# Between two stages: fewer weight splits ahead, two of them on GpSimd, rows turned by halves, and head norms that wait longer

## The chip, the cores and the metric

The kernel runs on one core of one Trainium2 chip. The metric is device time in microseconds (us) of that core. A core has TensorE (matrix products and transposes), VectorE, ScalarE and GpSimd, and SyncE, whose queue issues most DMAs. Each engine works through its own instruction list in order and waits on semaphores for the others.

## The reference, cut to what matters

Two transformer blocks over 256 tokens of width 1024, batch 1, all in fp32:

```
block 1 (16 meta tokens are put in front, only the 256 tokens are returned)
  h = h + 0.5 * swiglu(rms_norm(h))                      # 1024 -> 2 x 2816 -> 1024
  h = h + token_mixer(rms_norm(h))                       # two kinds of attention, gated, w_out
  h = h + 0.5 * swiglu(rms_norm(h))
block 2 (two layers; the mixer is gated MLP over tokens in layer 0, differential attention in layer 1)
  h = h + post_norm(mixer(pre_norm(h)))
  h = h + post_norm(squared_relu_mlp(pre_norm(h)))       # 1024 -> 4096 -> 1024
  h = h + post_norm((p @ w_proj) * sigmoid(pre_norm(h) @ w_gate + b))   # "ple"
```

In the token mixer, queries and keys of 8 heads (and the 2 key heads of the windowed kind) are normalised head by head before attention.

## The kernel before, in words

**Tiles.** The tokens lie in tiles of 128 rows: tile 0 and tile 1, and in block 1 a third of 16 meta rows (`META`). A stage is one weight matrix (or group) applied to all tiles. Its weights come as *pieces*: 256 rows by up to 512 columns, 512 KB, in the order of one list, `stream`, that runs through all stages.

**A piece's way.** SP loads it into one of 4 raw buffers (`load`, which waits until the piece four before it has been split). Products run in a reduced fp32 format, so each piece is *split* in two: ScalarE copies it to `w_hi` (L1602) and VectorE subtracts that from the raw piece to get `w_lo` (L1760). There are 6 slots for split pieces. A *product* (piece times tile) is two groups of three matmuls, hi x hi, hi x lo and lo x hi (L1491 to L1493). The operand `x_t` is split likewise, by `turn_split`: TensorE transposes a row tile (L1502), ScalarE copies out `x_t_hi` (L1608), VectorE subtracts for `x_t_lo` (L1764).

**The order of work** is written out by a planner in Python: it appends items to one list, and each engine's program is that list cut to its own items. `products` lists a stage's pieces: the first `lead` pieces for tile 0, then for tile 1, then the middle piece by piece, then the last `tail` pieces tile by tile (6 and 6 unless said). With `skew` (mix_out, gmlp_out, attn_out) tile 1 follows tile 0 by five pieces instead. When the last tile has used a piece, `release` frees its slot, and `advance` at once appends splits for all free slots, so that splits of the next stage are listed during the last products of this one. After every 512 columns of product a `tick` passes: `defer(fn, units)` puts work off by that many ticks, and fillers (`chores`: attention) are taken one or two per tick.

**A border between stages.** When a tile's last product of a stage is listed, its epilogue adds to the residual `h`. Where there is a post norm (block 2) that takes a chain: squares on ScalarE (L1621), times gain on VectorE (L1788), mean (L1770, L1773), a power on GpSimd (L2123), then per half row `h` plus the scaled part (L1792). `pre_norm` then makes the row for the next stage, half by half (L1778), and puts off, by 5 ticks, the turning of both halves and, right behind it, `find_scale` (the row's own squares and power, needed only in the next stage's epilogue).

**The mixer.** `head_norm` squares a tile's heads (L1653), sums on VectorE (L1831, L1833), takes the power on GpSimd (L2127), and two ticks later lists `scale_rows` on VectorE (L1837, L1840), which frees the bank of products; two ticks is also the wait of `by_head` for the meta rows' values. Its buffers come from `temps`, a ring of 4.

Of the kernel before, what the change touches and what calls it, by code (L numbers as in the profile page):

```python
# [16 lines left out]
P = 128  # L17
# [133 lines left out]
def plan(w):  # L151
# [46 lines left out]
    "split": ("act", "dve"), "product": ("pe",), "turn": ("pe", "act", "dve"), "lift": ("pe", "act"),  # L198
# [17 lines left out]
def two_blocks(nc, w, out):  # L216
# [85 lines left out]
    loads, splits, released = [], [], []  # L302

    def load_next():
        n = len(loads)
        b, j = stream[n]
        loads.append(add("load", slot=n % RAW_SLOTS, to=raw[:, n % RAW_SLOTS, :, 0:b.n], source=b.source(j)))

    def split_next():
        n = len(splits)  # L310
        b, j = stream[n]
        slot = n % SPLIT_SLOTS
        splits.append(add("split", source=raw[:, n % RAW_SLOTS, :, 0:b.n], hi=w_hi[:, slot, :, 0:b.n],
                          lo=w_lo[:, slot, :, 0:b.n],
                          freed=released[n - SPLIT_SLOTS] if n >= SPLIT_SLOTS else ()))
        if len(loads) < len(stream):
            load_next()

    def advance():
        while len(splits) < min(len(released) + SPLIT_SLOTS, len(stream)):  # L320
            split_next()

# [64 lines left out]
    def products(blocks, x, epilogue, lead=SPLIT_SLOTS, tail=SPLIT_SLOTS, skew=0):  # L387


        pieces = [(b, j) for b in blocks for j in range(b.pieces)]  # L390
        held = {}

        def go(b, j, t):
            if t not in b.tiles:
                return
            operand, k0 = x(b)
            freed = ()
            if (b, t) not in held:
# [13 lines left out]
            operand.free[t] = (item.on("pe"),)  # L412
            if t == b.tiles[-1]:
                release(item)
            if j == b.pieces - 1:
                epilogue(b, t, held.pop((b, t)), item.on("pe"))
            tick(b.n)

        if skew:
            for i in range(len(pieces) + skew):  # L420
                if i >= skew:
                    go(*pieces[i - skew], 1)
                if i < len(pieces):
                    go(*pieces[i], 0)
            return
        lead = min(lead, len(pieces))
        cut = max(lead, len(pieces) - tail)
        for t in ALL_TILES:
            for b, j in pieces[:lead]:
                go(b, j, t)  # L430
        for b, j in pieces[lead:cut]:
            for t in b.tiles:
                go(b, j, t)
        for t in ALL_TILES:
            for b, j in pieces[cut:]:
                go(b, j, t)

    def products_by_feature(blocks, epilogue):

        for b in blocks:  # L440
            held = [banks.take() for _ in range(b.n // P)]
            for j in range(b.pieces):
                slot = (b.at + j) % SPLIT_SLOTS
                ks = range(j * PIECE_K, (j + 1) * PIECE_K)
                for f, (bank, freed) in enumerate(held):
                    cols = slice(f * P, (f + 1) * P)
                    item = add("product", piece=b.at + j, bank_freed=freed if j == 0 else (), first=j == 0,
# [36 lines left out]
    def pre_norm(t, gain, units=5):  # L484

        n = ROWS[t]
        marks = []
        x_t.forget(t)
        for half in range(2):
            s = HALVES[half]  # L490
            ready = settle(t, half)
            marks.append(add("rows", to=row[t][0:n, s], rows=h[t][0:n, s], gain=gain.ap(n, half * COLS, COLS),
                             ready=(ready, gain.mark()), freed=row_free[t]).on("dve"))
        gain.done(marks[1])
        added = h_ready[t]

        def find_scale():
            r = stat()[0:n, :]
            sums = [square_sum(h[t][0:n, s], added[i]) for i, s in enumerate(HALVES)]
# [163 lines left out]
    add_half("ffn1", hid, lambda t: pre_norm(t, mix_pre))  # L663
# [22 lines left out]
    log_f = rsb("log_f", [P, 3, HEADS])  # L686
    log_f_sum = rsb("log_f_sum", [P, 2, HEADS])
# [20 lines left out]
    def meta_values(source, width, scale, ready, to, name):  # L708

        buf, freed = temps.take()  # L710
# [3 lines left out]
        def by_head():  # L714
# [11 lines left out]
            temps.give(buf, item.on("pe"))  # L726
# [5 lines left out]
    def head_norm(t, source, heads, gain_i, twice, ready, then):  # L732
# [3 lines left out]
        buf, freed = temps.take()  # L736
# [7 lines left out]
        def scale_rows():  # L744
# [10 lines left out]
            then(buf, ("head_read", item.n + 1), item.on("dve"))  # L755

        defer(scale_rows, 2)

    def store_turned(t, buf, c0, chunks, to, col0, scale, ready, mark):
        def turn_it():  # L760
# [5 lines left out]
            temps.give(buf, item.on("pe"))  # L766
# [288 lines left out]
    def mixer_out(b, t, bank, mark):  # L1055
        v = add("add_whole", to=h[t][:, b.c0:b.c0 + b.n], source=bank[:, :], ready=(mark,)).on("dve")
        banks.give(bank, v)
        if b.name[1] == 0:
            h_ready[t] = (v,)
        else:  # L1060
            h_ready[t] += (v,)
            pre_norm(t, ffn2_pre)
# [8 lines left out]
    glu("ffn2", region, lambda t: pre_norm(t, gmlp_pre))  # L1071
# [41 lines left out]
    def ple(i, then):  # L1113
# [21 lines left out]
        products(stages["ple", i], lambda b: (x_t if b.name[0] == "gate" else p_t, 0), gated, lead=5, tail=5)  # L1135
# [28 lines left out]
    def gmlp_in(b, t, bank, mark):  # L1164
# [37 lines left out]
        def gate_u():  # L1202
# [6 lines left out]
            def turn_it():  # L1209
# [14 lines left out]
                                                     lambda t: pre_norm(t, ffn_pre)), skew=SPLIT_SLOTS - 1)  # L1224
# [4 lines left out]
    mlp(0, region, lambda t: pre_norm(t, ple_pre))  # L1229
# [35 lines left out]
    ple(0, lambda t: pre_norm(t, attn_pre))  # L1265
# [123 lines left out]
    for t in TILES:  # L1389
# [5 lines left out]
                                                     lambda t: pre_norm(t, ffn_pre2)), skew=SPLIT_SLOTS - 1)  # L1395
# [4 lines left out]
    mlp(1, region, lambda t: pre_norm(t, ple_pre2))  # L1400
# [54 lines left out]
    def sync_program(sp):  # L1455
        on = Waits(sp)
        for it in order.items:
            if it.kind == "load":
                if it.n >= RAW_SLOTS:
                    on.wait_ge(signal["split.dve"], it.n - RAW_SLOTS + 1)  # L1460
# [21 lines left out]
    def tensor_program(pe):  # L1482
        on = Waits(pe)

        def product(it):
            on.wait_all(it.bank_freed)
            on.wait_ge(signal["split.dve"], it.piece + 1)
# [267 lines left out]
    def vector_program(dve):  # L1755
        on = Steps(dve, signal["dve_step"])

        def split(it):
            on.wait_ge(signal["split.act"], it.n + 1)
            dve.tensor_tensor(it.lo, it.source, it.hi.bitcast(F32), ALU.subtract).then_inc(signal["split.dve"], 1)  # L1760
# [331 lines left out]
    def gpsimd_program(pool):  # L2092
# [27 lines left out]

        def rsqrt(it):
# [20 lines left out]
        work = {"identity": identity, "masks": masks, "table_ones": table_ones, "fetch": fetch, "rsqrt": rsqrt,  # L2142
# [57 lines left out]
```

## Time and profile before

| | |
|---|---|
| median of 3 runs | 1367.25 us (1364.48 to 1370.09) |
| the profiled execution | 1365.06 us, of it a span of 1363.3 us from first to last instruction |
| TensorE matmuls | 95% of the span, mean granted clock 0.977 |
| VectorE, ScalarE, GpSimd | 58%, 48%, 5% of the span |
| splits on VectorE (L1760) | 396, 470.2 us, 1197 ns each |
| splits on ScalarE (L1602) | 396, 408.7 us, 1037 ns each |

A span is read as the time of one engine's list. The busy time of TensorE is a union of modelled matmuls, so what counts is where it waits and for whom. A granted clock of 1.00 is 2.4 GHz and 0.50 is 1.2 GHz; a value between is a mean over a stretch.

### The profile page before, as it was taken

To read this page: it belongs to the slowest core of one execution; us is meant where nothing else is said; L and a number is where in the kernel's file an instruction comes from. 1 tells how busy PE (TensorE), PEld (TensorE's weight loads), DVE (VectorE), ACT (ScalarE), POOL (GpSimd) and SP (SyncE) were. 2 spreads that over 40 slices of the span, in tenths; PEclk is the share of its full clock that TensorE was granted. 3 is DMA by queue.
4 is the path that set the end of the run, shared out by engine and by line. 5 is a ranking of instruction groups with operands and counts; after the bars stand their busy time and mean duration, and the time that the engine had idled before them with its cause. 6 is when DMAs were issued, how large, how long until landed. Compare 5 with 4: busy or idle time off the path is not lost.

```text
span 1363.3 us, 16513 instructions
## 1 busy us (share of the span) xinstructions
PE 1296.2 (95%) x6399; PEld 1040.2 (76%) x6399; DVE 785.0 (58%) x1191; ACT 652.0 (48%) x1015; POOL 64.8 (5%) x100
## 2 busy tenths in 40 slices
PE   6999999998899999999998999998899998999997
PEld 5999867666678788878787888886676677888875
DVE  5554442457656655445567665446766657655456
ACT  5444331445555454434465554445465545554443
POOL 2000000111100000000100000002000000000000
PEclk9999999999899999999999999999899989999998
DMA  8544543444234655456555554555552315536541
GB/s 272 186 155 155 170 155 93 147 153 127 85 98 155 199 187 185 139 170 216 181 185 190 194 172 168 194 189 155 187 172 90 124 47 199 186 134 218 191 157 60
DMA packets 112830, 219.42 MB, mean 161 GB/s; under 512 B 7282, under 2 KB 12418, under 8 KB 112624
## 3 DMA queue, kind: packets, MB, share of 16 engines
q1 hardware_dynamic: 111536, 215.67, 48.1%
q0 software_dynamic: 1216, 2.70, 1.1%
q8 instruction: 51, 0.84, 0.2%
q14 instruction: 27, 0.22, 0.0%
HBM read 217.26 MB, written 1.08 MB: 160 GB/s over the span
## 4 chain that ended last, share of the span: by engine, by line
PE 80%; DVE 9%; ACT 4%; issue 3%; DMA 2%; POOL 1%; DVEq 0%; SPq 0%; POOLq 0%; ACTq 0%
PE bank L1491 25%; PE bank L1493 24%; PE bank L1492 24%; DVE weights_lo L1760 3%; PE bank L1502 3%; ACT weights_hi L1602 2%; DMA weights_raw<-in_ple_w_gate 1%; DVE h L1792 1%; PE bank L1577 1%; DVE row L1778 1%; ACT prob L1672 1%; DMA w_s_rows<-in_a_w_s 1%; ACT squares L1621 1%; PE bank L1570 1%; DVE temp L1788 0%
## 5 line engine op out<-in xcount | busy, mean ns | idle before, releaser
L1760 DVE TENSOR_TENSOR weights_lo<-weights_raw,weights_hi 128x1024 fp32r<-128x1024 f32 (+1 forms) x396 | 470.2, 1197 | 401.0 <-ACT weights_hi L1602 399.6
L1602 ACT ACTIVATE weights_hi<-weights_raw 128x1024 fp32r<-128x1024 f32 (+1 forms) x396 | 408.7, 1037 | 410.6 <-PE bank L1493 359.0
L1491 PE MATMUL bank<-weights_hi,x_t_hi 128*128 128x512 f32 (+3 forms) x968 | 389.2, 402 | 17.4 <-DVE x_t_lo L1764 17.4
L1492 PE MATMUL bank<-weights_lo,x_t_hi 128*128 128x512 f32 (+3 forms) x968 | 380.4, 393 | 0.0
L1493 PE MATMUL bank<-weights_hi,x_t_lo 128*128 128x512 f32 (+3 forms) x968 | 379.5, 392 | 0.0
L1491 PEld LDWEIGHTS bank<-weights_hi,x_t_hi 128*128 128x128 f32 (+1 forms) x968 | 183.1, 189 | 65.3 <-issue 19.0
L1493 PEld LDWEIGHTS bank<-weights_hi,x_t_lo 128*128 128x128 f32 (+1 forms) x968 | 182.3, 188 | 42.6 <-issue 0.3
L1492 PEld LDWEIGHTS bank<-weights_lo,x_t_hi 128*128 128x128 f32 (+1 forms) x968 | 182.8, 189 | 37.5 <-issue 0.6
L1491 PE MATMUL bank<-x_t_hi,weights_hi 128*128 128x272 f32 x352 | 103.0, 293 | 2.0 <-DVE x_t_lo L1764 2.0
L1493 PE MATMUL bank<-x_t_hi,weights_lo 128*128 128x272 f32 x352 | 102.9, 292 | 0.0
L1492 PE MATMUL bank<-x_t_lo,weights_hi 128*128 128x272 f32 x352 | 102.3, 291 | 0.0
L1491 PE MATMUL bank<-weights_hi,mlp_hid_hi 128*128 128x512 f32 x256 | 101.7, 397 | 0.0
L1492 PE MATMUL bank<-weights_lo,mlp_hid_hi 128*128 128x512 f32 x256 | 101.2, 395 | 0.0
L1493 PE MATMUL bank<-weights_hi,mlp_hid_lo 128*128 128x512 f32 x256 | 101.2, 395 | 0.0
L1491 PE MATMUL bank<-weights_hi,ffn_hid_hi 128*128 128x512 f32 (+1 forms) x220 | 87.7, 399 | 0.4 <-DVE weights_lo L1760 0.4
L1493 PE MATMUL bank<-weights_hi,ffn_hid_lo 128*128 128x512 f32 (+1 forms) x220 | 87.4, 397 | 0.0
L1492 PE MATMUL bank<-weights_lo,ffn_hid_hi 128*128 128x512 f32 (+1 forms) x220 | 87.1, 396 | 0.0
L2123 POOL TENSOR_TENSOR stats<-stats,minus_half 128x1 f32<-128x1 f32 (+1 forms) x32 | 21.3, 667 | 1021.5 <-DVE stats L1773 1021.4
L1491 PEld LDWEIGHTS bank<-x_t_hi,weights_hi 128*128 128x128 f32 x352 | 67.3, 191 | 2.4 <-issue 2.4
L1492 PEld LDWEIGHTS bank<-x_t_lo,weights_hi 128*128 128x128 f32 x352 | 67.6, 192 | 0.0
L1493 PEld LDWEIGHTS bank<-x_t_hi,weights_lo 128*128 128x128 f32 x352 | 67.4, 192 | 0.0
L1493 PEld LDWEIGHTS bank<-weights_hi,mlp_hid_lo 128*128 128x128 f32 x256 | 48.1, 188 | 11.6
(270 smaller groups left out, 1199.0 us busy)
## 6 DMA issues: line engine op xcount, KB each, us to landing
weights_raw<-in_ffn_w_in SPq DMA_DIRECT2D x80, 512.0 KB, 4.1
weights_raw<-in_f_w_up SPq DMA_DIRECT2D x64, 512.0 KB, 3.7
weights_raw<-in_f_w_down SPq DMA_DIRECT2D x64, 512.0 KB, 4.3
weights_raw<-in_ffn_w_out SPq DMA_DIRECT2D x44, 512.0 KB, 4.4
weights_raw<-in_w_in SPq DMA_DIRECT2D x32, 512.0 KB, 3.6
weights_raw<-in_b_w_qkv SPq DMA_DIRECT2D x24, 512.0 KB, 4.6
weights_raw<-in_a_w_in SPq DMA_DIRECT2D x16, 512.0 KB, 4.4
weights_raw<-in_ple_w_gate SPq DMA_DIRECT2D x16, 512.0 KB, 4.6
```

Source lines behind the costliest of these rows:

```text
L1491: pe.matmul(it.to, sh, mh, start=it.first and i == 0, stop=False)
L1492: pe.matmul(it.to, sh, ml, start=False, stop=False)
L1493: last = pe.matmul(it.to, sl, mh, start=False, stop=it.last and end)
L1502: last = pe.transpose(to, rows, ident[0:n, 0:n])
L1570: pe.matmul(to1, q1, k1, start=True, stop=False)
L1577: last = pe.matmul(to, weights, values, start=first, stop=end)
L1602: act.activation(it.hi, it.source, ACT.Copy).then_inc(signal["split.act"], 1)
L1621: act.activation(it.junk, it.source, ACT.Square, accum_out=it.total).then_inc(signal["square.act"], 1)
L1672: act.activation(it.prob, it.prob, ACT.Exp, bias=it.neg, scale=-1.0, accum_out=it.total).then_inc(signal[f"{it.kind}.act"], 1)
L1760: dve.tensor_tensor(it.lo, it.source, it.hi.bitcast(F32), ALU.subtract).then_inc(signal["split.dve"], 1)
L1778: dve.tensor_tensor(it.to, it.rows, it.gain, ALU.mult).then_inc(signal["rows.dve"], 1)
L2123: pool.tensor_tensor(it.to, it.m, it.half, ALU.pow).then_inc(signal["rsqrt.pool"], 1)
```

## The change

- At a border (`stage_ends`, when tile 0's row is asked for) the next two splits are given to GpSimd (ScalarE still makes `w_hi`). Then splits are listed only up to two pieces past the product being listed, until `stage_begins` (with the last tile's `find_scale`) lifts this. `split` carries its own mark, so loads and products wait for the engine that made it.
- `pre_norm` turns the first half of a row after 3 ticks and the second after 4, and finds the scale after 5; tile 1's half rows are listed after 1 and 2 ticks. A next gain is loaded after the second turn.
- In the ple stages `lead` and `tail` are 4 and 6 instead of 5 and 5.
- `head_norm` lists `scale_rows` after 4 ticks for 8 heads (still 2 for the 2 key heads), and has two buffers more; the meta rows' values have buffers of their own.

```diff
     def split_next():
...
+        engine = "pool" if on_pool[0] else "dve"
+        split_count[engine] += 1
         splits.append(add("split", source=raw[:, n % RAW_SLOTS, :, 0:b.n], hi=w_hi[:, slot, :, 0:b.n],
-                          lo=w_lo[:, slot, :, 0:b.n],
+                          lo=w_lo[:, slot, :, 0:b.n], engine=engine, mark=(f"split.{engine}", split_count[engine]),
                           freed=released[n - SPLIT_SLOTS] if n >= SPLIT_SLOTS else ()))
+        if on_pool[0]:
+            on_pool[0] -= 1
...
     def advance():
         while len(splits) < min(len(released) + SPLIT_SLOTS, len(stream)):
+            if on_pool[0] == 0 and len(splits) >= begun[0] + 2:
+                break
             split_next()
+
+    def stage_ends():
+        on_pool[0] = 2
+
+    def stage_begins():
+        on_pool[0] = None
+        advance()
...
         def go(b, j, t):
...
+            begun[0] = max(begun[0], b.at + j + 1)
+            advance()
-            item = add("product", piece=b.at + j, bank_freed=freed, first=j == 0, last=j == b.pieces - 1,
+            item = add("product", split=splits[b.at + j].mark, bank_freed=freed, first=j == 0, last=j == b.pieces - 1,
...
-    def pre_norm(t, gain, units=5):
+    def pre_norm(t, gain, last):
...
+        if t == 0:
+            stage_ends()
...
+        def scaled_rows(half):
             s = HALVES[half]
             ready = settle(t, half)
+            marks[half] = add("rows", to=row[t][0:n, s], rows=h[t][0:n, s], gain=gain.ap(n, half * COLS, COLS),
+                              ready=(ready, gain.mark()), freed=row_free[t]).on("dve")
+
+        def turn_half(half):
+            item = turn_split(row[t][:, HALVES[half]], t, 4, x_t, 4 * half, marks[half])
+            if half:
+                row_free[t] = (item.on("pe"),)
+                gain.done(marks[1])
 
         def find_scale():
+            if t == last:
+                stage_begins()
...
-        defer(lambda: turn_row(t, marks), units)
-        defer(find_scale, 0)
+        if t == 1:
+            defer(lambda: scaled_rows(0), 1)
+            defer(lambda: scaled_rows(1), 2)
+        else:
+            scaled_rows(0)
+            scaled_rows(1)
+        defer(lambda: turn_half(0), 3)
+        defer(lambda: turn_half(1), 4)
+        defer(find_scale, 5)
...
+    more_temps = Ring([rsb(f"head_rows{i}", [P, COLS]) for i in range(2)])
+    meta_rows = [(rsb(f"{x}_meta", [N_META, n]), ()) for x, n in (("vb", KV_W), ("va", FOX_W))]
...
     def head_norm(t, source, heads, gain_i, twice, ready, then):
...
-        buf, freed = temps.take()
+        ring = more_temps if more_temps.free else temps
+        buf, freed = ring.take()
...
-        defer(scale_rows, 2)
+        defer(scale_rows, 4 if heads == HEADS else 2)
...
-        products(stages["ple", i], lambda b: (x_t if b.name[0] == "gate" else p_t, 0), gated, lead=5, tail=5)
+        products(stages["ple", i], lambda b: (x_t if b.name[0] == "gate" else p_t, 0), gated, lead=4, tail=6)
...
     def gpsimd_program(pool):
...
+        def split(it):
+            if it.engine == "pool":
+                on.wait_ge(signal["split.act"], it.n + 1)
+                pool.tensor_tensor(it.lo, it.source, it.hi.bitcast(F32), ALU.subtract).then_inc(signal["split.pool"], 1)
```

## Rows read from the trace of the kernel before

**Rows 1.** The page, busy time by engine: us, share of the span, instructions.

```profile
PE 1296.2 (95%) x6399; PEld 1040.2 (76%) x6399; DVE 785.0 (58%) x1191; ACT 652.0 (48%) x1015; POOL 64.8 (5%) x100
```

**Rows 2.** Waits of TensorE: for whom, us in total, times, longest.

```profile
PE bank L1491 <- DVE x_t_lo L1764: 19.4, 9, 5.1
...
PE bank L1502 <- DVE row L1778: 7.4, 7, 2.6
PE bank L1502 <- DVE prob L1931: 6.5, 4, 3.5
```

**Rows 3.** Stretches: length, busy us (instructions) PE, PEld, DVE, ACT, POOL; PEclk, DMA, GB/s.

```profile
460.80:478.96 18.16, 17.27 (x83) 13.98 (x82) 14.19 (x21) 11.79 (x19) 0.56 (x1) 1.00 0.72 228
655.46:674.04 18.58, 18.57 (x90) 15.02 (x88) 13.36 (x18) 12.05 (x19) 3.06 (x4) 1.00 0.61 193
733.56:757.06 23.50, 19.96 (x85) 16.00 (x83) 18.48 (x30) 12.49 (x25) 2.56 (x3) 0.85 0.58 200
926.13:949.42 23.29, 19.13 (x83) 14.98 (x82) 17.51 (x27) 13.41 (x22) 5.56 (x8) 0.93 0.55 189
963.35:990.79 27.44, 20.68 (x87) 15.95 (x86) 19.66 (x33) 13.53 (x26) 2.20 (x4) 0.88 0.49 166
1120.29:1142.66 22.37, 18.86 (x84) 15.14 (x82) 18.43 (x30) 12.33 (x24) 2.58 (x3) 0.92 0.61 205
...
344.90:355.60 10.70, 7.24 (x22) 5.22 (x23) 8.14 (x25) 3.83 (x11) 3.65 (x4) 0.68 0.17 51
```

**Rows 4.** Timeline of VectorE, gmlp_out to mlp 0: start us, us, instruction, [idle before].

```profile
737.34 0.69 DVE L1778 TENSOR_TENSOR row<-h,gains 128x512 f32<-128x512 f32 x1
...
738.73 0.69 DVE L1778 TENSOR_TENSOR row<-h,gains 128x512 f32<-128x512 f32 x1
739.34 1.22 DVE L1760 TENSOR_TENSOR weights_lo<-weights_raw,weights_hi 128x1024 fp32r<-128x1024 f32 x1
...
741.08 3.49 DVE L1760 TENSOR_TENSOR weights_lo<-weights_raw,weights_hi 128x1024 fp32r<-128x1024 f32 x3
744.48 1.28 DVE L1764 TENSOR_TENSOR x_t_lo<-bank,x_t_hi 128x512 fp32r<-128x512 f32 x2
```

**Rows 5.** Timeline of TensorE at the same border.

```profile
739.34 1.03 PE L1502 MATMUL bank<-identity,row 128*128 128x128 f32 x8
740.13 0.48 PE L1491 MATMUL bank<-weights_hi,x_t_hi 128*128 128x512 f32 x1
740.45 0.39 PE L1492 MATMUL bank<-weights_lo,x_t_hi 128*128 128x512 f32 x1
740.68 0.40 PE L1493 MATMUL bank<-weights_hi,x_t_lo 128*128 128x512 f32 x1
...
745.31 0.77 PE L1491 MATMUL bank<-weights_hi,x_t_hi 128*128 128x512 f32 x1 [3.54 <-DVE x_t_lo L1764]
```

**Rows 6.** Timeline of VectorE, mlp 0 to ple 0 and ple 0 to qkv.

```profile
929.47 0.69 DVE L1778 TENSOR_TENSOR row<-h,gains 128x512 f32<-128x512 f32 x1
...
964.61 0.69 DVE L1961 TENSOR_TENSOR row<-bank,temp 128x512 f32<-128x512 f32 x1 [0.77 <-ACT temp L1700]
...
968.55 0.69 DVE L1778 TENSOR_TENSOR row<-h,gains 128x512 f32<-128x512 f32 x1
```

**Rows 7.** GpSimd's instructions by line and form: count, busy us, mean ns, idle before.

```profile
L2140 POOL COPY prob_meta<-prob 128x32 f32<-128x32 f32 x16 | 5.4, 335 | 66.5 <-DVE prob L1931 66.5
...
L2107 POOL TENSOR_SCALAR_AFFINE_SELECT causal_neg_between_zeros<-causal_neg_between_zeros 128x128 f32<-128x128 f32 x1 | 0.3, 294 | 0.1
```

**Rows 8.** Timeline of GpSimd, gmlp_out to mlp 0.

```profile
746.15 1.46 POOL L2123 TENSOR_TENSOR stats<-stats,minus_half 128x1 f32<-128x1 f32 x1 [9.63 <-DVE stats L1773]
748.19 0.55 POOL L2123 TENSOR_TENSOR stats<-stats,minus_half 128x1 f32<-128x1 f32 x1 [0.58 <-DVE stats L1773]
```

**Rows 9.** Timeline of VectorE in the mixer.

```profile
346.15 0.69 DVE L1837 TENSOR_TENSOR temp<-bank,stats 128x512 f32<-128x512 f32 x1 [0.61 <-POOL stats L2127]
...
347.48 0.16 DVE L1928 RECIPROCAL stats<-stats 128x2 f32<-128x2 f32 x1
```

More of the change, by code:

```diff
@@ L197 @@
     "load": (), "gain": (), "fetch": (), "store": (), "region": (),
-    "split": ("act", "dve"), "product": ("pe",), "turn": ("pe", "act", "dve"), "lift": ("pe", "act"),
+    "split": ("act", "dve", "pool"), "product": ("pe",), "turn": ("pe", "act", "dve"), "lift": ("pe", "act"),
     "square": ("act",), "rsqrt": ("dve", "pool"), "rows": ("dve",), "rows_scaled": ("dve",), "gained": ("dve",),
@@ L302, in two_blocks @@
     loads, splits, released = [], [], []
+    begun, on_pool = [0], [None]
+    split_count = Counter()
     def load_next():
@@ L306, in load_next @@
         b, j = stream[n]
-        loads.append(add("load", slot=n % RAW_SLOTS, to=raw[:, n % RAW_SLOTS, :, 0:b.n], source=b.source(j)))
+        loads.append(add("load", slot=n % RAW_SLOTS, to=raw[:, n % RAW_SLOTS, :, 0:b.n], source=b.source(j),
+                         freed=(splits[n - RAW_SLOTS].mark,) if n >= RAW_SLOTS else ()))
     def split_next():
@@ L446, in products_by_feature @@
                     cols = slice(f * P, (f + 1) * P)
-                    item = add("product", piece=b.at + j, bank_freed=freed if j == 0 else (), first=j == 0,
+                    item = add("product", split=splits[b.at + j].mark, bank_freed=freed if j == 0 else (), first=j == 0,
                                last=j == b.pieces - 1, to=bank[:, 0:KEYS],
@@ L482, in turn_row @@
         row_free[t] = (item.on("pe"),)
-    def pre_norm(t, gain, units=5):
+    def pre_norm(t, gain, last):
         n = ROWS[t]
-        marks = []
+        marks = {}
         x_t.forget(t)
-        for half in range(2):
+        if t == 0:
+            stage_ends()
+        def scaled_rows(half):
             s = HALVES[half]
             ready = settle(t, half)
[L492 to L495, printed above, removed]
+            marks[half] = add("rows", to=row[t][0:n, s], rows=h[t][0:n, s], gain=gain.ap(n, half * COLS, COLS),
[5 more added lines that the diff above has]
+                gain.done(marks[1])
         def find_scale():
+            if t == last:
+                stage_begins()
             r = stat()[0:n, :]
-            sums = [square_sum(h[t][0:n, s], added[i]) for i, s in enumerate(HALVES)]
+            sums = [square_sum(h[t][0:n, s], h_ready[t][i]) for i, s in enumerate(HALVES)]
             p, x_t.mean[t] = rsqrt_of_halves(r, sums, EPS)
             x_t.scale[t] = (r, p)
-        defer(lambda: turn_row(t, marks), units)
-        defer(find_scale, 0)
+        if t == 1:
[7 more added lines that the diff above has]
+        defer(find_scale, 5)
     def pre_norm_whole(t, gain, units=0):
@@ L754, in scale_rows, with store_turned @@
                        ready=(p, m_hg[gain_i]))
-            then(buf, ("head_read", item.n + 1), item.on("dve"))
-        defer(scale_rows, 2)
-    def store_turned(t, buf, c0, chunks, to, col0, scale, ready, mark):
+            then((ring, buf), ("head_read", item.n + 1), item.on("dve"))
+        defer(scale_rows, 4 if heads == HEADS else 2)
+    def store_turned(t, rows, c0, chunks, to, col0, scale, ready, mark):
+        ring, buf = rows
         def turn_it():
@@ L1228, in two_blocks @@
     ple_pre = Gain(9, 2)
-    mlp(0, region, lambda t: pre_norm(t, ple_pre))
+    mlp(0, region, lambda t: pre_norm(t, ple_pre, 1))
     region.close()
@@ L1486, in product @@
             on.wait_all(it.bank_freed)
-            on.wait_ge(signal["split.dve"], it.piece + 1)
+            on.wait_all([it.split])
             for i in range(PIECE_K):
```

29 lines of the change are left out of this document (14 added, 15 removed).

## The prediction, made before the changed kernel ran

> **What bounds the kernel.** Read first the line of busy times [rows 1]: TensorE is busy 1296.2 of 1363.3 us, every other engine under 60% of the span. So TensorE sets the end, and only two things can be won: the 67 us in which it stands, and stretches at a low clock. The list of waits of TensorE says where it stands [rows 2]: 19.4 us in nine waits for `x_t_lo` (VectorE's half of the next stage's operand), 7.4 us in seven waits for `row`, 6.5 us in four for `prob`. The table by stretches [rows 3] then takes the borders between stages one by one, each from the end of tile 0's last product in one stage to tile 1's first in the next. In order: mix_out to ffn2, ffn2 to gmlp, gmlp to mlp 0, mlp 0 to ple 0, ple 0 to qkv, attn_out to mlp 1; mlp 1 to ple 1 repeats the fourth, and the last line is in the mixer.
>
> Lay one measure on these. A product is six matmuls that start 0.23 us apart [rows 5], 1.39 us. Turning a whole row holds the next matmul for 0.79 us (739.34 to 740.13, rows 5). The second line of rows 3 has 12 products and two turns: 12 x 1.39 + 1.58 = 18.26 of its 18.58 us, at full clock, so the measure fits. The rest is exposed time:
> - mix_out to ffn2, 11 products: 18.16 - 16.87 = 1.3 us; ffn2 to gmlp: 0.3.
> - gmlp to mlp 0, 11 products: 6.6; attn_out to mlp 1: 5.5.
> - mlp 0 to ple 0, 11: 6.4; mlp 1 to ple 1, its repetition, another 6.4.
> - ple 0 to qkv, 11 and a turn of p (half a row, 0.4): 27.44 - 17.27 = 10.2.
>
> Together 36.7 us. Those with a large sum also show a granted clock of 0.85 to 0.93, the others 1.00: the clock falls from 2.4 to 1.2 GHz behind the long stalls, and a stretch at 0.93 of 23.29 us gave away 1.6 us.
>
> Why TensorE waits shows in VectorE's order at gmlp to mlp 0 [rows 4]: tile 0's row is ready at 739.42, its turn starts at 739.34 and frees TensorE's output by 740.4, yet `x_t_lo` starts at 744.48, because splits of 1.16 to 1.22 us for the next stage stand ahead of it (three of them 741.08 to 744.57). TensorE stands 3.54 us [rows 5], then runs at half clock.
>
> **The change, part by part.** The measured run took 1365.06 us, its span and 1.8 us around it; the median of the runs shown is 1367.25, 2.2 above. I work against the first and carry the difference over.
>
> *Splits off VectorE, a gain.* From tile 0's end to the next stage's fifth tick only two splits are made ahead, both by GpSimd, then one per product. At gmlp to mlp 0 four VectorE splits (one at 739.34, three from 741.08, 4.7 us) leave the way of `x_t_lo`. It would follow its row by the turn and ScalarE's copy, some 2 us, and so come well before the five remaining products end. That stall of TensorE goes at all five post-norm borders. ScalarE no longer stops in a split whose weights have not been loaded, so tile 1's chain starts at once.
>
> *Turns at ticks 3 and 4 instead of 5, a loss.* What is late next is the row itself. The turn of the first half is queued in TensorE after two more products, 2.78 us after tile 0's end. The row's chain is not shortened: at gmlp the first half is ready at 738.03 [rows 4], 4.47 us after 733.56; at mlp 0 at 930.16, 4.03 us after 926.13 [rows 6]. TensorE, in order, stands 1.7 and 1.25 us there with ready products behind it, and as much again at tile 1. At ple 0 the chain from the gating (964.61) to the first half (969.24) is 4.6 us [rows 6]; begun at tile 0's end it gives 1.9 us per tile. The second half arrives one product later, in time. Where there is no post norm (ffn1, mix_out, ffn2) a row needs an add and a multiplication of about 0.7 us each, under 2.78: no stall.
>
> *Splits as wanted, a small loss.* For tile 1 VectorE now has one split between its two half rows where the stage before ended with six products a tile, and one per 1.39 us after it, together with the `x_t_lo`. I count 0.7 us at the second turn and 0.7 at the fourth product there, 0.5 at borders with staggered tiles, 0.4 at the plain ones. With cover gone altogether, each of three such splits costs 1.2 us: 3.6 per border.
>
> Sum after the change: staggered post-norm borders 2 x (1.7 + 1.7 + 0.5) = 7.8 for 12.1 before; mlp to ple 2 x (2.5 + 1.4) = 7.8 for 12.8; ple to qkv 3.8 + 1.4 = 5.2 for 10.2; the plain ones 1.0 for 1.6, and 0.4 more at ffn1 to mix, which had none. That is -4.3 - 5.0 - 5.0 - 0.6 + 0.4 = -14.5 us.
>
> *Clock.* The stall of 3.54 came with a fall, the 1.3 us of the first line of rows 3 with none; the new ones of 1.7 to 1.9 lie between. Bounds: no fall, or one of 1.6 us at each of five borders, 8 us. I take two, +3.3.
>
> *GpSimd's split.* No row shows a subtraction of 128x1024 on GpSimd. From below: a mask over 128 columns took 0.29 us [rows 7], eight times that is 2.4. From above: copies of 32 columns took 335 ns on average, 32 times that is 10.7 us. I take 2.4, the wider row. It is hidden as long as both are done when product 2 of the next stage wants the second: the first can start some 2.7 us after tile 0's end (a product and ScalarE's half), the second is wanted 12 us after it (six products, turns, the 1.3 us stall, one product). So up to 4.65 us a split costs nothing; at 10.7 the second is 12 us late. The pow of tile 1's norm is queued behind both, wanted at much the same time.
>
> The row of 746.15 [rows 8] is a pow of one column that took 1.46 us beside a VectorE split, the one of 748.19 took 0.55: GpSimd waited. The Trainium skill (GPSIMD Engine Reference, Key points) says that GpSimd shares its SBUF interfaces with VectorE and contends with instructions that have two SBUF inputs; the add and the row multiplication are such. The row agrees, with GpSimd the one that yields; by the rule GpSimd's start would slip to the rows' end, 5.9 us after tile 0's end, and two splits of 2.4 are still in time. An estimate from that page's two-input figure (4497 ns at 2048 columns) is about 2.3 us for 1024.
>
> *Mixer.* Head rows of the wide heads wait four ticks for their powers, not two. At 345.54 VectorE stands 0.61 us for GpSimd, then makes a tile's rows of the heads, and only at 347.48 goes on to `prob` [rows 9], for which TensorE stands 3.5 us, the longest of its four [rows 2]. With the rows moved back `prob` comes 1.94 us earlier. The clock of that stretch, 0.68 of 10.70 us, gave away 3.4; I take half, 1.7. Together -3.6. The other side: banks are held two ticks longer, and attention starts up to 2.8 us (two products) later. I put both at nothing: the list of waits [rows 2], 15 rows for TensorE, names no reader of such a bank, and gate products cover attention; uncovered it is +2.8.
>
> *Moved without cost:* the next gain's load is issued with the second turn, so SP no longer waits for rows ahead of weight loads; ple's block order (lead 4, tail 6) moves one product from one side of the border to the other.
>
> Total -14.5 + 3.3 - 3.6 = -14.8: 1350.3 for the measured run, about 1352 carried to the median.
>
> **Rivals.**
> 1. *More is won* (0.15): the clock falls nowhere and the mixer's whole loss goes: -14.5 - 1.9 - 3.4 is -19.8; if chains also start sooner, half of the early stalls (15.6 us in all) go, -7.8: 1340 to 1347. For: rows 2 has most waits behind VectorE. Against: the row chain has no slack to lose.
> 2. *The wait only moves* (0.15): every post-norm border keeps a fall of the clock (4.7 us more), and the splits as wanted cost half-way from what I count there to 3.6 (6.4 more at five borders): -14.8 + 11.1 = -3.7, 1364. For: seven waits for `row` now, up to 2.6 us, and the low clock at ple [rows 2, 3].
> 3. *GpSimd holds VectorE off* (0.1), the opposite of the row of 746.15: each add or row may wait for a split of 2.4. One such wait on each of eight borders for tile 0, 19 us with no gain left: 1371. By the skill's rule above this is its other reading.
> 4. *GpSimd is late, slower* (0.1): at the start of each stage TensorE waits for piece 1 of the weights. From 4.65 us a split it decides; at 6.6, the middle of the two ends, it is 3.9 us late at eight borders, +31: 1383. For: the copies are slow per column. Against: the mask is not, and it is the wider.
>
> **Numbers.** The forecast has 0.5 with a range of its own of 1343 to 1361. Within 0.5% (6.8 us, what a measurement tells from no change) lie 1360 to 1374. Faster: 0.5 and 0.15, and a few hundredths of rival 2: 0.67. Same: rivals 2 and 3: 0.22. Slower: rival 4 and a bit of 3: 0.11. The range of 8 in 10 runs from rival 1 to between rivals 3 and 4: 1336 to 1371.
>
> **What would show it.** Right: `x_t_lo` out of TensorE's waits at the post-norm borders, waits for `row` longer in their place (ten of 1.2 to 1.9 us); exposed times of 3.9 to 5.2 in the same stretches with a clock near 1.00; GpSimd's splits of 2 to 5 us; the `prob` wait near 344.9 down to some 1.5 us. Wrong: waits for `weights_lo` at a stage's first products, adds or rows of VectorE idle before a GpSimd split ends, or `row` waits followed by a low clock.

## The result: 1384.7 us, slower by 1.3%, and the profile after

The changed kernel takes 1384.70 us (median of four, 1381.94 to 1387.30) against 1366.53 us (four, 1364.48 to 1370.09) for the kernel before: ratio 1.0133, 95% interval 1.0104 to 1.0162. The forecast was 1352 us. The profiled execution took 1387.30 us, the slowest of the four.

The page's line of busy time answers to [rows 1]: GpSimd has 16 instructions and 37.7 us more, and TensorE waits longer with 95% shown as busy. VectorE's total is the same, although 16 of its splits are gone (470.2 us of splits before, 452.1 after); where the 18 us went shows below.

```profile
PE 1311.8 (95%) x6399; PEld 1046.5 (76%) x6399; DVE 786.4 (57%) x1175; ACT 651.8 (47%) x1015; POOL 102.5 (7%) x116
```

TensorE's waits in the kernel after (answers to [rows 2]):

```profile
PE bank L1542 <- DVE row L1819: 29.6, 11, 6.1
...
PE bank L1531 <- DVE weights_lo L1801: 5.7, 10, 1.5
PE bank L1542 <- DVE prob L1972: 4.4, 3, 2.6
PE bank L1531 <- DVE x_t_lo L1805: 3.1, 2, 2.0
```

`x_t_lo` went from 19.4 to 3.1 us, as foreseen, but `row` from 7.4 to 29.6. The stretches of the kernel after, from and to the same matmuls as in [rows 3]; the seventh is mlp 1 to ple 1, 23.29 us before:

```profile
460.16:477.58 17.42, 17.30 (x84) 13.82 (x83) 12.17 (x18) 11.28 (x18) 5.38 (x3) 1.00 0.60 189
652.22:672.71 20.49, 19.39 (x90) 15.13 (x89) 11.44 (x17) 12.59 (x20) 7.85 (x6) 1.00 0.52 151
730.57:756.68 26.11, 21.36 (x85) 15.93 (x84) 20.46 (x28) 12.71 (x25) 7.89 (x6) 0.87 0.42 137
925.74:951.75 26.01, 20.74 (x83) 15.77 (x82) 18.43 (x24) 12.29 (x19) 11.82 (x13) 0.87 0.38 95
965.70:996.61 30.91, 22.23 (x88) 17.40 (x86) 21.33 (x33) 15.29 (x29) 6.49 (x6) 0.83 0.39 125
1135.62:1163.20 27.58, 20.67 (x84) 15.62 (x83) 20.43 (x28) 12.55 (x24) 7.14 (x6) 0.88 0.39 128
1332.26:1357.28 25.02, 18.31 (x84) 13.75 (x83) 18.50 (x24) 12.30 (x19) 7.19 (x5) 1.00 0.30 106
sum 173.54, PE 139.99 PEld 107.41 DVE 122.77 ACT 89.01 POOL 53.76; mean PE 20.00 PEld 15.34 DVE 17.54 ACT 12.72 POOL 7.68
```

Together 173.5 us against 156.6, 16.9 more where the forecast had 11.6 fewer. All five borders with a post norm are longer. So is ffn2 to gmlp, which has none, by 1.9 us; 1.02 of it is a wait for `weights_lo`, and with splits listed three pieces ahead (run 11) that stretch takes 18.90. In the profiled executions the attention between the fifth and the sixth stretch is longer too, 139.0 us against 129.5; run 12 comes to it.

Why shows in the timeline of the kernel after, at ffn1 to mix (the first two lines) and at gmlp to mlp 0 (answers to [rows 4, 5]; start, length):

```profile
243.01 4.78 POOL L2165 TENSOR_TENSOR weights_lo<-weights_raw,weights_hi 128x1024 fp32r<-128x1024 f32 x2 [3.77 <-ACT weights_hi L1642]
244.85 0.69 DVE L1805 TENSOR_TENSOR x_t_lo<-bank,x_t_hi 128x512 fp32r<-128x512 f32 x1 [2.53 <-ACT x_t_hi L1648]
...
732.99 0.55 POOL L2169 TENSOR_TENSOR stats<-stats,minus_half 128x1 f32<-128x1 f32 x1 [36.01 <-DVE stats L1814]
...
733.57 0.75 DVE L1833 SCALAR_TENSOR_TENSOR h<-temp,stats,h 128x512 f32<-128x512 f32 x1 [0.66 <-POOL stats L2169]
733.62 5.68 POOL L2165 TENSOR_TENSOR weights_lo<-weights_raw,weights_hi 128x1024 fp32r<-128x1024 f32 x2
...
734.36 2.72 DVE L1819 TENSOR_TENSOR row<-h,gains 128x512 f32<-128x512 f32 x1
737.00 2.85 DVE L1833 SCALAR_TENSOR_TENSOR h<-temp,stats,h 128x512 f32<-128x512 f32 x1
...
737.13 1.12 PE L1542 MATMUL bank<-identity,row 128*128 128x128 f32 x4 [3.35 <-DVE row L1819]
737.90 0.78 PE L1531 MATMUL bank<-weights_hi,x_t_hi 128*128 128x512 f32 x1
...
739.89 0.69 DVE L1819 TENSOR_TENSOR row<-h,gains 128x512 f32<-128x512 f32 x1
```

GpSimd's power releases VectorE's add and its own two splits at once. The add (733.57, a moment before the first split) takes its usual 0.75 us. The row multiplication behind it takes 2.72 us instead of 0.69, the second add 2.85 instead of 0.74, and only when both splits are over does a row take 0.69 again. TensorE stands 3.35 us for the first half row and then runs at half clock (a matmul every 0.43 us, not 0.23).

By instruction (count: least/median/longest in ns, first and last start), the kernel after:

```profile
L1819 DVE TENSOR_TENSOR row<-h,gains x32: 681/692/2720, 231.8 to 1352.5; 128x512 f32<-128x512 f32 x32
L1833 DVE SCALAR_TENSOR_TENSOR h<-temp,stats,h x24: 740/750/2916, 733.6 to 1382.3; 128x512 f32<-128x512 f32 x24
L1805 DVE TENSOR_TENSOR x_t_lo<-bank,x_t_hi x52: 202/684/693, 15.8 to 1356.0; 128x512 fp32r<-128x512 f32 x48, 128x64 fp32r<-128x64 f32 x4
```

The same two in the kernel before:

```profile
L1778 DVE TENSOR_TENSOR row<-h,gains x32: 681/691/695, 231.9 to 1331.3; 128x512 f32<-128x512 f32 x32
...
L1792 DVE SCALAR_TENSOR_TENSOR h<-temp,stats,h x24: 744/750/753, 736.6 to 1360.0; 128x512 f32<-128x512 f32 x24
```

The 32 row multiplications take 29.7 us in all (21.5 before) and the 24 adds 28.4 (17.8), 18.8 us more: in the profile the time for which such an instruction is held is part of its own length, not idle time before it, and it fills the place of the splits that are gone. `x_t_lo`, one of whose inputs is a PSUM bank, keeps its time: at 244.85 it takes 0.69 us amid GpSimd's splits of 243.01 to 247.8.

### The profile page after: what moved, and what is told of

The parts are those of the page before. It is cut to its first block, busy times and chain, and to the rows that moved or that the text cites. A ratio compares the mean times of both kernels' runs of the same rounds, so it can differ in the third digit from the quotient of the medians.

```text
span 1385.6 us, 16495 instructions
## 1 busy us (share of the span) xinstructions
PE 1311.8 (95%) x6399; PEld 1046.5 (76%) x6399; DVE 786.4 (57%) x1175; ACT 651.8 (47%) x1015; POOL 102.5 (7%) x116
## 4 chain that ended last, share of the span: by engine, by line
PE 80%; DVE 10%; ACT 4%; issue 3%; DMA 2%; POOL 1%; DVEq 0%; SPq 0%; POOLq 0%; ACTq 0%
PE bank L1531 25%; PE bank L1533 24%; PE bank L1532 24%; PE bank L1542 4%; DVE weights_lo L1801 3%; ACT weights_hi L1642 2%; DVE row L1819 1%; DVE h L1833 1%; PE bank L1610 1%; PE bank L1607 1%; DMA weights_raw<-in_ffn_w_out 1%; ACT prob L1712 1%; DVE temp L1829 1%; ACT squares L1661 1%; DMA weights_raw<-in_ple_w_proj 1%
## 5 line engine op out<-in xcount | busy, mean ns | idle before, releaser
L1801 DVE TENSOR_TENSOR weights_lo<-weights_raw,weights_hi 128x1024 fp32r<-128x1024 f32 (+1 forms) x380 | 452.1, 1196 | 390.7 <-ACT weights_hi L1642 389.7
L1531 PE MATMUL bank<-weights_hi,x_t_hi 128*128 128x512 f32 (+3 forms) x968 | 393.9, 407 | 6.5 <-DVE weights_lo L1801 5.1
L2169 POOL TENSOR_TENSOR stats<-stats,minus_half 128x1 f32<-128x1 f32 (+1 forms) x32 | 17.7, 553 | 759.7 <-DVE stats L1814 759.4
L1542 PE MATMUL bank<-identity,row 128*128 128x128 f32 x160 | 30.3, 326 | 40.8 <-DVE row L1819 29.6
```

The costliest lines, as they stand in the source:

```text
L1531: pe.matmul(it.to, sh, mh, start=it.first and i == 0, stop=False)
L1542: last = pe.transpose(to, rows, ident[0:n, 0:n])
L2169: pool.tensor_tensor(it.to, it.m, it.half, ALU.pow).then_inc(signal["rsqrt.pool"], 1)
```

## The experiments

Two theories to start with. A: a VectorE instruction with two SBUF inputs that is issued while GpSimd subtracts ends only after that subtraction, so GpSimd's splits hold up the row's chain at the five post-norm borders. B: GpSimd is harmless; turning halves two ticks earlier than the row is ready costs the time. Medians in us; "after" and "before" name the kernels that each diff starts from; every ratio is to the kernel before, run beside it.

**1. The border splits back on VectorE** (after).

```diff
-        engine = "pool" if on_pool[0] else "dve"
+        engine = "dve"
```

> The changed kernel, but the two splits at a border are made by VectorE instead of GpSimd; all else as changed. Theory A (GpSimd's split keeps VectorE's instructions with two SBUF inputs waiting until it ends): the stretched row and h instructions at the borders go back to 0.7 us, the stalls for row at tile 0 fall from 3.2 to 6.1 us to under 2, the low clock behind them goes: about 1362 us, 20 or more under the changed kernel's 1384.7. Theory B (the early turns alone cost it, TensorE standing before ready products): 1380 to 1385, stalls for row unchanged.

1358.18 (1355.98 to 1363.51, ten runs), ratio 0.9952 [0.9928, 0.9976]. TensorE's waits for tile 0's row fall to 1.15 to 1.35 us at four borders, 3.55 at ple 0 to qkv; in all (29.6 in the kernel after):

```profile
PE bank L1542 <- DVE row L1819: 15.3, 10, 3.5
```

As A says: some 26 us hang on which engine makes 16 splits. Of the 28 us between the two profiled executions some 20 lie in the seven stretches (152.9 us here), and 8 in the attention (130.6 us here).

**2. Both halves turned at tick 5** (after).

```diff
-        defer(lambda: turn_half(0), 3)
-        defer(lambda: turn_half(1), 4)
+        defer(lambda: turn_half(0), 5)
+        defer(lambda: turn_half(1), 5)
```

> The changed kernel, but both halves are turned at tick 5 as before; GpSimd still makes two splits. Theory A: the second half row is still held until some 10 us after tile 0's end, so TensorE stands at the later turn instead: 1382 to 1392 us, row instructions of VectorE still 2 to 3 us long. Theory B: the stalls for row go, 1365 to 1370.

1383.86 (1380.06 to 1392.73, four), ratio 1.0148 [1.0095, 1.0201]: no gain. With two more products as cover, waits of 2.82 to 2.83 us for the row remain at four borders, and 2.3 to 4.5 us for `weights_lo` come behind them. B falls here, though not by this run alone, in which the waits for `weights_lo` grew from 5.7 to 19.8 us in all; runs 1 and 3 leave the early turns as they are, and the time falls.

**3. GpSimd's splits held until tile 0's row is made** (after).

```diff
+        if t == 0:
+            rows_done[0] = (marks[1],)
...
             if it.engine == "pool":
+                on.wait_all(it.after)
                 on.wait_ge(signal["split.act"], it.n + 1)
```

> The changed kernel, but GpSimd's two splits at a border wait until tile 0's second half row is made. Theory A: row and h at 0.7 us, stalls for row of 1.2 to 1.9 us, splits of 2.4 us still in time for the next stage: about 1358 us. Theory B: as the changed kernel, 1380 to 1385. If GpSimd's splits come too late then, waits for weights_lo at a stage's start of some 2 us each.

1358.61 (1351.97 to 1363.72, ten), ratio 0.9941 [0.9913, 0.997]. The same 16 GpSimd splits, moved by some 3 us, cost nothing. They gain nothing either: with VectorE making them (run 1) the time is the same. Its splits by form, and two of its stretches (gmlp to mlp 0, ple 0 to qkv):

```profile
L2169 POOL TENSOR_TENSOR weights_lo<-weights_raw,weights_hi 128x1024 fp32r<-128x1024 f32 x16 | 38.6, 2433 | 254.2 <-ACT weights_hi L1645 179.7 <-DVE row L1822 74.5
```

```profile
727.71:748.95 21.24, 18.47 (x84) 13.88 (x83) 16.33 (x28) 12.72 (x25) 6.93 (x6) 1.00 0.52 162
...
953.36:981.36 28.00, 21.10 (x88) 16.35 (x87) 20.17 (x33) 15.17 (x29) 6.91 (x6) 0.88 0.43 132
```

21.24 us at full clock where the kernel after has 26.11 at 0.87. All seven add up to 150.7, in an execution that was the fastest of the ten (1351.97).

**4. Only GpSimd's two splits per border** (before, all else as it was).

```diff
+        engine = "pool" if on_pool[0] else "dve"
...
+        if t == 0:
+            stage_ends()
```

> The kernel before with one part alone: the two splits after tile 0's end are made by GpSimd; splits are made ahead as before, turns at tick 5, head norms and ple order as before. Theory A: the chain of tile 0 is late by some 4 us at the five borders with a post norm, against 2.4 us of splits taken off VectorE: 1372 to 1385 us. Theory B: GpSimd's help is harmless, 1358 to 1367.

1377.46 (1376.17 to 1378.43, four), ratio 1.0091 [1.0056, 1.0127]. Row waits of 2.82 to 2.85 us at four borders and 4.50 at ple 0 to qkv: alone it makes the old kernel some 12 us slower (1365.79 beside it). A VectorE split, which reads two SBUF inputs as well, is held too: at the three plain borders one of them took 3.11 to 3.19 us instead of 1.23.

**5. Each GpSimd split as two instructions of 512 columns** (after).

```diff
-                pool.tensor_tensor(it.lo, it.source, it.hi.bitcast(F32), ALU.subtract)...
+                for i in range(PIECE_K):
+                    last = pool.tensor_tensor(it.lo[:, i, :], it.source[:, i, :], it.hi[:, i, :].bitcast(F32), ALU.subtract)
```

> The changed kernel with each of GpSimd's border splits made as two instructions of 512 columns in place of one of 1024; the same work on GpSimd at the same place. Theory A (an add or a row of VectorE that is issued beside a GpSimd subtraction ends only with that instruction): the cover of each ends half as far away, so the stretched add and row take at most some 1.4 to 2.0 us in place of 2.72 and 2.85 at gmlp to mlp 0, the wait of tile 0's turn there falls from 3.35 to 1.6 to 2.6, and the time to 1365 to 1379. Rival: the two engines share a rate, so that what counts is GpSimd's total work beside VectorE; then add and row, the waits of 3.2 to 3.4 and the time (1380 to 1390) stay.

1371.39 (1368.11 to 1376.58, ten), ratio 1.004 [1.0021, 1.006]: about half of the 26 us gone with the same work in the same place. In the profiled executions the seven stretches are 8 us shorter than in the kernel after (165.1), and the attention, with a clock of 0.93, is 10 us shorter (129.1). The timeline of its border gmlp to mlp 0:

```profile
734.68 1.85 DVE L1833 SCALAR_TENSOR_TENSOR h<-temp,stats,h 128x512 f32<-128x512 f32 x1 [0.66 <-POOL stats L2171]
734.72 6.30 POOL L2166 TENSOR_TENSOR weights_lo<-weights_raw,weights_hi 128x512 fp32r<-128x512 f32 x4
736.57 1.63 DVE L1819 TENSOR_TENSOR row<-h,gains 128x512 f32<-128x512 f32 x1
738.13 1.77 DVE L1833 SCALAR_TENSOR_TENSOR h<-temp,stats,h 128x512 f32<-128x512 f32 x1
...
738.26 0.66 PE L1542 MATMUL bank<-identity,row 128*128 128x128 f32 x4 [3.38 <-DVE row L1819]
...
739.93 1.64 DVE L1819 TENSOR_TENSOR row<-h,gains 128x512 f32<-128x512 f32 x1
```

Four GpSimd instructions in 6.30 us, four VectorE instructions of 1.63 to 1.85: one waits for each, so what VectorE waits for is the end of an instruction; two engines that only share a rate would have left the 2.72 and 2.85 us as they were. The wait of tile 0's turn at this place stayed at 3.38, against my 1.6 to 2.6, since add and row now both wait; at mlp 0 to ple 0 it fell from 3.18 to 2.10.

**6. Only the halves: turns at ticks 3 and 4, tile 1's half rows after 1 and 2** (before).

```diff
+        if t == 1:
+            defer(lambda: scaled_rows(0), 1)
+            defer(lambda: scaled_rows(1), 2)
...
+        defer(lambda: turn_half(0), 3)
+        defer(lambda: turn_half(1), 4)
```

> The kernel before with one part alone: half rows turned at ticks 3 and 4, tile 1's half rows listed after 1 and 2 ticks; all splits on VectorE, made ahead as before. If the early turns cost what the prediction says (1.2 to 1.9 us of standing per tile at five borders) and the splits still stand ahead of x_t_lo: 1364 to 1370 us. If the early turn lets x_t_lo pass ahead of the splits, as it is listed two products earlier: 1357 to 1362.

1387.39 (1386.2 to 1393.53, four), ratio 1.0178 [1.0139, 1.0217]: a miss. TensorE waits 4.2 to 7.8 us for tile 1's row at the post-norm borders. I suspected the late listing, and took it back:

**7. The same with tile 1's half rows listed at once.** The first three added lines of the diff above are left out.

> The kernel before with only the half turns at ticks 3 and 4, tile 1's half rows listed at once as before and not after 1 and 2 ticks; all splits made ahead by VectorE. The run with the half turns and the late rows took 1387.4. If its waits of 4.2 to 7.8 us for tile 1's row came from the late listing, behind splits, they fall to under 2 us here and the time is 1358 to 1370. Rival: the splits made ahead stand in front of tile 1's post-norm chain anyway; then the waits for tile 1's row stay above 3 us, and the time at 1378 to 1390.

1385.99 (1384.43 to 1388.42, four), ratio 1.0145 [1.0112, 1.0178]: the rival of this run. The timeline of VectorE and of the turn at gmlp to mlp 0:

```profile
742.72 1.22 DVE L1800 TENSOR_TENSOR weights_lo<-weights_raw,weights_hi 128x1024 fp32r<-128x1024 f32 x1
...
747.92 1.21 DVE L1800 TENSOR_TENSOR weights_lo<-weights_raw,weights_hi 128x1024 fp32r<-128x1024 f32 x1
749.05 0.14 DVE L1810 TENSOR_SCALAR stats<-stats 128x1 f32<-128x1 f32 x1
...
749.37 1.22 DVE L1800 TENSOR_TENSOR weights_lo<-weights_raw,weights_hi 128x1024 fp32r<-128x1024 f32 x1
...
752.94 0.69 DVE L1818 TENSOR_TENSOR row<-h,gains 128x512 f32<-128x512 f32 x1
...
753.68 1.11 PE L1541 MATMUL bank<-identity,row 128*128 128x128 f32 x4 [4.19 <-DVE row L1818]
```

Five splits (742.72 to 750.6) stand ahead of tile 1's norm. VectorE's way from the end of tile 0's row to tile 1's first half row is as long as in the kernel before, 10.8 us (742.80 to 753.63 here, 739.42 to 750.25 there). There TensorE's 3.54 us for tile 0's `x_t_lo` [rows 5], and the half clock behind it, gave VectorE that time; with that stall gone, tile 1's turn pays. So the early turns need the splits held back.

**8. Only the splits as wanted, all by VectorE, turns at tick 5** (before).

```diff
+            if on_pool[0] == 0 and len(splits) >= begun[0] + 2:
+                break
```

> The kernel before with one part alone: after two VectorE splits a border's further splits are held back until wanted; turns at tick 5. If the VectorE splits ahead of x_t_lo were the cost of the borders: x_t_lo out of TensorE's waits there, 1355 to 1361 us. If later splits then come late: waits for weights_lo of 1 us and more at stage starts, 1364 to 1370.

1364.92 (1362.4 to 1368.06, ten), ratio 0.9997 [0.9977, 1.0016]: the wait only changes its name. Its waits of TensorE:

```profile
PE bank L1528 <- DVE weights_lo L1798: 18.0, 8, 3.7
PE bank L1528 <- DVE x_t_lo L1802: 10.1, 8, 2.8
```

**9. Only the mixer's head norms** (before).

```diff
-        defer(scale_rows, 2)
+        defer(scale_rows, 4 if heads == HEADS else 2)
```

> The kernel before with one part alone: head rows of the 8-head norms listed four ticks after their powers, with the two buffers more. As predicted: the longest wait for prob (3.5 us) falls to some 1.5, about 3.6 us in all: 1362 us. Rival (attention only moves, other waits take its place): 1365 to 1367.

With the buffers that go with it, 1361.6 (1358.39 to 1369.58, ten), ratio 0.9985 [0.9962, 1.0008]. The wait for `prob` of 3.50 us is gone, 2.57 and 1.59 remain in earlier places, as in the whole change. The size foreseen (-3.6) is inside the interval, and so is nothing.

**10. GpSimd after the rows, halves turned at ticks 4 and 5, ple's order as before** (number 3 with this).

```diff
-        defer(lambda: turn_half(0), 3)
-        defer(lambda: turn_half(1), 4)
+        defer(lambda: turn_half(0), 4)
+        defer(lambda: turn_half(1), 5)
```

> The changed kernel, GpSimd's splits waiting until tile 0's second half row is made, half rows turned at ticks 4 and 5 instead of 3 and 4, ple with lead 5 and tail 5 as before. The row chains of 4.0 to 4.5 us then end just before the turn (4.2 us after the tile's end), so the ten stalls for row of 1.2 to 1.4 us should go: about 1350 us against 1358.6 with ticks 3 and 4. If splits as wanted are late behind the later turns, waits for weights_lo take their place: 1358 to 1362.

1359.82 (1355.6 to 1363.58, ten), ratio 0.9959 [0.9938, 0.998]. The row's waits of 1.2 us are gone at four borders, and waits for `weights_lo` of 1.45 to 2.31 us stand in their place. So the list of splits was now too short:

**11. The same with splits up to three pieces ahead.**

```diff
-            if on_pool[0] == 0 and len(splits) >= begun[0] + 2:
+            if on_pool[0] == 0 and len(splits) >= begun[0] + 3:
```

> GpSimd's splits held behind tile 0's row and halves turned at ticks 4 and 5, as in the run with those two edits (1359.8), but further splits listed up to three pieces past the product, not two. If the waits for weights_lo there (1.45 to 2.31 us at seven borders, 13.5 us together) came only from a list that runs too short ahead, they go, the rows keep their slack, and the time is 1343 to 1353, below all the others. Rival: the third split stands in front of x_t_lo or of tile 1's rows instead, so waits for these of 1 to 2 us return, and the time stays at 1355 to 1362.

1348.12 (1345.56 to 1354.88, six), ratio 0.9867 [0.9839, 0.9894], the best of all; no wait for `weights_lo` is over 0.8 us. Its stretches at gmlp to mlp 0 and mlp 0 to ple 0, and the sum of the seven:

```profile
727.39:747.31 19.92, 18.15 (x85) 14.01 (x84) 16.10 (x27) 12.70 (x25) 6.34 (x5) 1.00 0.56 181
916.37:935.42 19.05, 18.01 (x83) 13.57 (x81) 16.26 (x23) 11.81 (x18) 11.96 (x13) 1.00 0.42 137
...
sum 140.41, PE 127.99 PEld 99.61 DVE 108.80 ACT 87.68 POOL 51.81; mean PE 18.28 PEld 14.23 DVE 15.54 ACT 12.53 POOL 7.40
```

**12. The changed kernel again.** In its first profile 125 us of the attention behind qkv_rest ran at a granted clock of 0.84, in the kernel before at 0.93, after the same waits (1.51 us for `k_t` in both).

> The changed kernel again, for the half clock in the attention behind qkv_rest: 37.5 us of it there in the first profile, 10 to 14 us in four other versions of the change. If that stretch is chance, this profile shows 7 to 20 us of it and the median comes out at 1373 to 1382; if the change brings it, 30 us or more stand there again and the median is 1382 to 1388. The row waits at the borders (3.2 to 3.4 us, five to six at ple 0 to qkv and attn_out to mlp 1) are the same either way.

1383.08 (1380.75 to 1385.29, four), ratio 1.0118 [1.009, 1.0146], the clock there 0.86; by my expectation that pointed to the change. At gmlp to mlp 0 tile 0's turn waited 5.54 us, not 3.35:

```profile
731.94 2.92 DVE L1833 SCALAR_TENSOR_TENSOR h<-temp,stats,h 128x512 f32<-128x512 f32 x1 [0.66 <-POOL stats L2169]
731.96 5.09 POOL L2165 TENSOR_TENSOR weights_lo<-weights_raw,weights_hi 128x1024 fp32r<-128x1024 f32 x2
...
734.89 2.71 DVE L1819 TENSOR_TENSOR row<-h,gains 128x512 f32<-128x512 f32 x1
```

Add and split are released together, and their starts lie 0.02 us apart here, 0.05 in the first profile (733.57, 733.62). There the add went ahead and took 0.75; here it is held as well, so the first half row stands behind two held instructions, not one. The 5.53 at attn_out to mlp 1 in the first profile has the same two (2.92 and 2.71). To tell the change's work from the moment at which those waits come, I shifted the attention, leaving the change alone:

**13 to 16. Four transposes of `qk_rows` repeated** three, five and seven times (after: meant to add 0.8, 1.6, 2.4 us) and five times (before).

```diff
-                             for j in range(4)],
+                             for j in range(4)] * (5 if not turned_qk[0] + turned_qk[1] else 1),
```

> The changed kernel with the first four transposes of qk_rows done three times over (same result), so that all that follows comes some 0.8 us later. If the low clock in the attention is a matter of the moment at which its waits come, one or more of the three shifts (0.8, 1.6, 2.4 us) brings the granted clock of these 125 us back from 0.84 to about 0.93, and that kernel's time falls by 8 to 11 us less its shift, to 1373 to 1378. If the change's own work causes it, the clock stays at 0.84 to 0.87 in all three and the time at 1383 to 1388.

> The same with the four transposes five times over, 1.6 us later. By the moment theory 1373 to 1379 and a clock of 0.93 in at least one of the three; by the other 1384 to 1389 and 0.84 to 0.87.

> The same with the four transposes seven times over, 2.4 us later. By the moment theory 1374 to 1380 and a clock of 0.93 in at least one of the three; by the other 1385 to 1390 and 0.84 to 0.87.

> The kernel before with the shift of 1.6 us. By the moment theory the clock of the 125 us may fall here from 0.93 to about 0.85 without any part of the change, and the time then rises by some 10 us to 1376 to 1380; by the other theory it stays at 0.93 and the time at 1366 to 1369.

The stretch of 125 us (PEclk is the third number from the end) in the kernel before, the kernel after, and after shifted by 1.6:

```profile
1000.00:1125.00 125.00, 117.53 (x516) 86.88 (x516) 79.99 (x193) 65.01 (x145) 4.61 (x5) 0.93 0.32 106
```

```profile
1008.00:1133.00 125.00, 118.43 (x475) 85.37 (x474) 73.42 (x174) 59.18 (x135) 4.05 (x4) 0.84 0.28 90
```

```profile
1010.00:1135.00 125.00, 114.13 (x525) 84.49 (x523) 78.63 (x191) 64.09 (x144) 5.23 (x6) 0.97 0.34 104
```

The three shifts give 0.92, 0.97 and 0.95 and medians of 1381.93, 1381.04 and 1383.04 (ratios 1.0122, 1.0104, 1.0134); before shifted 0.92 and 1367.59 (1.0017). Run 2 has 0.93 there, and run 6, in which GpSimd makes no split, 0.86. So the low clock there does not follow from the change's work. But the medians did not fall to my 1373 to 1380 either: without it, and less the shift, the change still costs 14 to 16 us (1381.04 - 1365.23 - 1.6 is 14.2). The borders hold it: the seven stretches add up to 175.7, 177.3 and 175.5 us in the three, against 156.6 before. What decides the clock in that attention is open.

## Why the prediction was wrong

**The step that failed** is the one on GpSimd's split: "It is hidden as long as both are done when product 2 of the next stage wants the second ... So up to 4.65 us a split costs nothing", with "The row agrees, with GpSimd the one that yields". The length was right: 2.4 taken, 2.43 on average where VectorE stays clear (run 3), and they were in time. But I priced the split by when its result is wanted, not by what it does to the engine beside it. The row of 746.15 [rows 8] had shown a pow of GpSimd that waited while a VectorE split ran. I read "GpSimd yields"; what the runs show is that the later of the two waits for the instruction of the other that is under way. The pow came second there; here the row comes second. The Trainium skill (GPSIMD Engine Reference, Key points) names the contention with VectorE instructions that have two SBUF inputs, and the trace agrees, with the 2.72 us above. Who waits and for how long that section does not say; that "GpSimd's start would slip" rests on the row of 746.15 alone.

**The term that it broke**, the row's chain "not shortened" and so, I assumed, not lengthened either, by border (TensorE's wait for tile 0's first half):

| | forecast | after | GpSimd held (run 3) |
|---|---|---|---|
| gmlp to mlp 0; attn_out to mlp 1 | 1.7 | 3.35 (5.54 in run 12); 5.53 | 1.36; 1.35 |
| mlp to ple | 1.25 | 3.18 and 3.18 | 1.16 and 1.16 |
| ple 0 to qkv | 1.9 | 6.14 | 4.35 |

**The clock** followed. I allowed two falls of 1.6 us. In the kernel after, four of the five stretches are at 0.83 to 0.88: 13% of 26.11 us is 3.4 for one, and 15.4 for the four (3.4, 3.4, 5.3, 3.3). The kernel before gave away 11.9 by the same measure, in five stretches at 0.85 to 0.93, so some 3.5 of the 16.9 us are clock and the rest is standing.

**Rival 3** had the mechanism, at a chance of 0.1, and was priced at one split of 2.4 per border on eight borders, 1371. Two things were off. At the three plain borders no row or add is held: there the rows are made before GpSimd starts (17.42 us at mix_out to ffn2, where GpSimd is busy for 5.38). At four of the five others two instructions are held, the row and an add, and at ple 0 to qkv one add (nine in all), and low clock comes on top.

**What held.** With GpSimd out of the way the forecast's borders come out nearly: 145.0 us for the seven, 150.7 in run 3 and 152.9 in run 1, and in run 3 nearly all of the difference is one border, ple 0 to qkv (22.4 against 28.0, of which the clock of 0.88 is 3.4). That term was mis-sized for its own reasons. TensorE's wait for tile 0's row is 4.35 us there, not 1.9. The chain takes 5.84 us from tile 0's end (953.36 to 959.20 in run 3), not 4.6: I began it at the gating's sum (L1961) at tile 0's end, and left out the two steps before it, on VectorE (L1955) and ScalarE (L1700). And TensorE has one product there before the turn, not two. Each is 1.2 us or a little more. `x_t_lo` left TensorE's waits at the borders. The mixer's wait of 3.50 fell to 1.59, as worked out, but one of 2.56 stands before it where there were 1.04 and 1.16.

**Luck of the combination.** That the borders come out nearly in runs 1 and 3 is partly luck: I costed early turns and held-back splits as separate terms that add. They don't: halves alone cost 21 us (run 6), held-back splits alone nothing (run 8), and both together, without GpSimd in the way and with the mixer's part, gain 7 to 8 (runs 1 and 3).

## What to carry to other kernels

- Work given to an idle engine is not off the path because its result is wanted late: ask which instructions of the busy engine run beside it, and where they take their inputs from. Beside a chain of VectorE instructions on SBUF, each GpSimd subtraction of 2.4 us here lengthened one of them by up to 2.2 us; held by 3 us it was free (run 3), and cut in two it cost about half (run 5).
- When an edit takes a stall away, look who lived on that stall: here tile 1's chain used tile 0's 3.54 us.

## What the runs showed of the hardware

A VectorE instruction with two SBUF inputs issued during a GpSimd one with two SBUF inputs took 2.71 to 2.92 us in the kernel after instead of 0.69 to 0.75, and 1.63 to 1.85 when GpSimd's was cut in half; with one input in PSUM it kept its 0.69. GpSimd too was held up: 5.68 us for two splits beside these, 4.78 for two where VectorE read PSUM (243.01). The granted clock of one and the same stretch of attention, with the same two longest waits of TensorE (2.6 to 2.9 us for `qk_rows`, 1.51 for `k_t`), was 0.84 to 0.97 from kernel to kernel; over its 125 us that is 16 us (0.13 x 125) which no edit of that stretch explains.
